# Output projection: token tiles 4 to 15 as six pairs of seven block products, with sums of w_out's blocks from a second load of it

**Profile.** One profiled execution on the slowest core, in us unless ns is written; L12 is line 12 of the kernel. 1 busy time (PEld: TensorE's weight loads), 2 busy tenths in 40 slices (PEclk: granted clock), 3 DMA queues, 4 the chain that ended last, 5 costly groups with the idle time before them and its releaser, 6 DMA issues. The chain is left out here.

```text
span 3362.6 us, 43705 instructions
## 1 busy us (share of the span) xinstructions
PE 3231.2 (96%) x16157; PEld 2632.0 (78%) x16157; DVE 1950.9 (58%) x2345; ACT 1240.3 (37%) x1871; POOL 1706.8 (51%) x1142
## 2 busy tenths in 40 slices
PE   5989999999999999999999999999999999898999
PEld 5767878888888778888878888888777788577887
DVE  8687355555555766793456555555758678355511
ACT  5323353333333443312343333333444312566511
POOL 5812856666666326542865556666523742244521
PEclk9999999999999999999999999999999999999999
DMA  6364111111111213323311111111212232425653
GB/s 233 115 132 133 51 52 56 50 50 50 54 52 50 94 44 125 119 101 134 113 60 48 53 50 50 50 54 52 94 48 103 94 122 99 178 79 181 209 149 105
DMA packets 156942, 309.90 MB, mean 92 GB/s; under 512 B 16752, under 2 KB 92016, under 8 KB 154112
## 3 DMA queue, kind: packets, MB, share of 16 engines
q1 hardware_dynamic: 140640, 265.88, 24.4%
q10 hardware_dynamic: 16160, 42.08, 3.3%
HBM read 234.98 MB, written 72.94 MB: 92 GB/s over the span
## 5 line engine op out<-in xcount | busy, mean ns | idle before, releaser
L2137 PE MATMUL ps_job<-AHL,WH 128*128 128x512 f32 x3072 | 951.6, 391 | 16.6 <-POOL WL L1531 10.0
L1531 POOL TENSOR_TENSOR WL<-WR,WH 128x1024 fp32r<-128x1024 f32 x170 | 427.0, 2512 | 770.8 <-ACT WH L1123 769.1
L2137 PEld LDWEIGHTS ps_job<-AHL,WH 128*128 128x128 f32 x3072 | 578.7, 189 | 141.2 <-POOL WL L1531 14.1
L2137 PE MATMUL ps_job<-AHL,WL 128*128 128x512 f32 x1536 | 599.8, 391 | 0.0
L1123 ACT CAST WH<-WR 128x1024 fp32r<-128x1024 f32 x214 | 225.0, 1052 | 752.7 <-PE ps_job L2137 509.3
L2137 PEld LDWEIGHTS ps_job<-AHL,WL 128*128 128x128 f32 x1536 | 289.8, 189 | 60.5
L1833 DVE SCALAR_TENSOR_TENSOR ps_job<-ps_job,RB 128x1024 f32<-128x1024 f32 (+1 forms) x80 | 79.9, 1017 | 405.6 <-PE ps_job L2137 396.1
L1592 POOL TENSOR_TENSOR OPS_L<-VS,OPS_H 128x1024 fp32r<-128x1024 f32 (+2 forms) x96 | 193.5, 2030 | 55.9 <-ACT OPS_H L1312 51.3
L2286 PE MATMUL ps_job<-OPS_H,WH 128*128 128x512 f32 x512 | 199.5, 390 | 0.7 <-POOL WL L1531 0.7
L2286 PE MATMUL ps_job<-OPS_L,WH 128*128 128x512 f32 x512 | 199.3, 389 | 0.0
L2286 PE MATMUL ps_job<-OPS_H,WL 128*128 128x512 f32 x512 | 199.3, 389 | 0.0
(11 more groups left out here) (535 smaller groups left out, 7209.3 us busy)
## 6 DMA issues: line engine op xcount, KB each, us to landing
WR<-in_wall SPq DMA_DIRECT2D x244, 512.0 KB, 3.3
fm_scratch<-VS ACTq DMA_DIRECT2D x32, 512.0 KB, 3.1
tm_scratch<-VS ACTq DMA_DIRECT2D x24, 512.0 KB, 2.7
s_Win<-in_x_chunk SPq DMA_DIRECT2D x8, 1024.0 KB, 7.9
s_U<-in_x_group SPq DMA_DIRECT2D x8, 1024.0 KB, 12.4
s_mt<-z_scratch SPq DMA_DIRECT2D x64, 128.0 KB, 4.6
prod_scratch<-s_Win SPq DMA_DIRECT2D x16, 512.0 KB, 2.6
X<-in_x_feat SPq DMA_DIRECT2D x2, 4096.0 KB, 15.8
```

Of the source, the lines that this page charges most:

```text
L1531: pool.tensor_tensor(dst, raw, src.bitcast(F32), ALU.subtract).then_inc(raw_free, 1)
L2137: last = pe.matmul(out, l, r, start=(k == 0 and i == 0), stop=(k == k_tiles - 1 and i == 2))
```

**Timings so far.**

| | us |
|---|---|
| median of 3 runs | 3364.89 |
| lowest, highest | 3364.85, 3367.53 |
| the profiled execution | 3364.18 |
| its span, first to last instruction | 3362.6 |
| mean granted clock of TensorE | 0.992 |

**Computes.**

```python
def second_block(x, norm_g, w_in, ..., w_out):
    h = split_columns(rms_norm(x, norm_g) @ w_in)
    att = chunk_band_attention(...)      # 256 features, times a gate
    ml = mlstm_chunkwise(...)            # 512 features, normalised, times a gate
    conv = causal_depthwise_conv(...)    # 256 features: layer norm, silu, times a gate
    mixed = jnp.concatenate([att, ml, conv], axis=-1)
    return x + mixed @ w_out             # (2048 x 1024) @ (1024 x 1024)
```

**Patch.** Tiles 1 to 3 stay as they are. Tiles 4 to 15 become six pairs (a, c) of two neighbouring tiles. Over a pair, `mixed` is a matrix of 2 x 2 blocks (two tiles by two halves of the features), and so is `w_out` (halves of the features by halves of the columns). Strassen's method in Winograd's form makes their product from seven block products where the plain way has eight. A block product is 4 x 3 = 12 matmuls of 128x512, so that a pair has 84 where it had 96.

What it needs besides:
- Four sums of `w_out`'s blocks, `T1` to `T4`. `w_out` is loaded a second time, 4 MB in rows of 4096 B, in two transfers that ACT issues as its first instructions in `finish`, into `o_tr`. DVE makes the sums there in place (four operations over 128x2048). ACT casts their high parts, `o_th` (eight over 128x1024), DVE subtracts for the low parts, `o_tl` (eight more).
- Four sums of the pair's blocks: three into `o_raw`, one in place into c (POOL), the high parts of the three (ACT, `o_sh`) and their low parts (POOL, `o_sl`).
- Sums of products on the way out: ACT keeps two products out of PSUM, DVE adds them to others.
- The loads are by pair: six blocks of `mixed` for each tile, the convolution's two blocks of both tiles into `o_mc`, the gates, and x. The four PSUM buffers change their part between pairs; x of the next pair is turned into the two buffers that the present pair does not use, between its third and fourth block product.

`mlstm_chunks` only keeps the addresses of two buffers, for the placing of the new ones. The diff, cut to what orders the work (the other functions that it calls are one to three instructions each, told above):

```diff
@@ finish: what is placed where @@
+FIRST_PAIR = 4
+N_OUT_PAIRS = (N_OT - FIRST_PAIR) // 2
...
+    tr = place("high", "o_tr", [P, KD, D])
+    t_l = nc.alloc_sbuf_tensor_at("o_tl", [P, KD, D], F32R, offset=high)
+    t_h = place("high", "o_th", [P, KD, D], F32R)
...
@@ sync @@
+            def load_rows(n):
+                for t in range(2):
+                    if n:
+                        sp.wait_ge(c_lo if t else s4_raw, n)
+                        if t == 0:
+                            sp.wait_ge(a_lo, n)
+                    else:
+                        sp.wait_ge(ml_done, FIRST_PAIR - 1 + t)
+                    sp.dma_start(m[:, t, 0:N_AM], by_tile(d["mixed"][0:N_AM, :, rows(tile_of(n, t))])).then_inc(ld_a[t], 16)
...
+            for c in range(2):
+                load(c + 2, c)
+                store(c)
+            load_conv(0)
+            load_rows(0)
+            load_x(0)
+            store(2)
+            load_conv(1)
+            load_x(1)
+            store(3)
+            for n in range(N_OUT_PAIRS):
+                if n:
+                    store_pair(n - 1)
+                if n + 1 < N_OUT_PAIRS:
+                    load_rows(n + 1)
+                if n + 2 < N_OUT_PAIRS:
+                    load_conv(n + 2)
+                    load_x(n + 2)
...
@@ scalar @@
+            for i, ks in enumerate((lower, upper)):
+                act.dma_start(tr[:, ks], d["w_out"][ks.start * P:ks.stop * P].rearrange("(k p) n -> p k n", p=P)).then_inc(ld_t[i], 16)
             act.preload_act_table_set("silu_and_others")
...
+            def first_high(n):
+                act.wait_ge(ld_a[0], 16 * (n + 1))
+                act.wait_ge(pgated, n + 1)
+                if n:
+                    act.wait_ge(q2, n)
+                else:
+                    act.wait_ge(y_done, FIRST_PAIR - 1)
+                act.copy(mh[0][:], m[:, 0]).then_inc(a_hi, 1)
+
+            def second_high(n):
+                act.wait_ge(wsum, 3 * n + 2)
+                if n:
+                    act.wait_ge(q4, n)
+                else:
+                    act.wait_ge(y_done, FIRST_PAIR)
+                act.copy(mh[1][:], m[:, 1]).then_inc(c_hi, 1)
...
+            def t_high(ks, i):
+                act.wait_ge(t_raw, i)
+                for k in range(ks.start, ks.stop):
+                    act.copy(t_h[:, k], tr[:, k]).then_inc(t_hi, 1)
+
+            conv_rows(2)
+            tile_high(2)
+            conv_rows(3)
+            tile_high(3)
+            pair_conv(0)
+            first_high(0)
+            t_high(lower, 2)
+            sums_high(0)
+            t_high(upper, 4)
+            last_sum_high(0)
+            pair_conv(1)
+            second_high(0)
+            for n in range(N_OUT_PAIRS):
...
@@ gpsimd @@
...
+                    pool.wait_ge(ml_done, FIRST_PAIR)
+                pool.tensor_tensor(m[:, :, N_AM:], by_tile(mc[:]), by_tile(zc), ALU.mult).then_inc(pgated, 1)
+                pool.wait_ge(pgated, n + 1)
+                pool.wait_ge(ld_a[0], 16 * (n + 1))
+                pool.wait_ge(ld_a[1], 16 * (n + 1))
+                if n:
+                    pool.wait_ge(sl_done, 2 * n)
+                pool.tensor_tensor(raw[:, 0], c[:, lower], c[:, upper], ALU.add).then_inc(wsum, 1)
+                pool.wait_ge(wsum, 3 * n + 1)
+                pool.tensor_tensor(c[:, lower], a[:, lower], c[:, lower], ALU.subtract).then_inc(wsum, 1)
+                pool.tensor_tensor(raw[:, 1], raw[:, 0], a[:, lower], ALU.subtract).then_inc(wsum, 1)
+                pool.wait_ge(a_hi, n + 1)
+                if n == 0:
+                    pool.wait_ge(y_done, FIRST_PAIR - 1)
+                else:
+                    pool.wait_ge(q2, n)
+                pool.tensor_tensor(ml[0][:], a, mh[0][:].bitcast(F32), ALU.subtract).then_inc(a_lo, 1)
+                pool.wait_ge(wsum, 3 * n + 3)
+                pool.tensor_tensor(raw[:, 2], a[:, upper], raw[:, 1], ALU.subtract).then_inc(s4_raw, 1)
+                pool.wait_ge(sh_done, 2 * n + 1)
+                pool.tensor_tensor(s_l[:, 0:2], raw[:, 0:2], s_h[:, 0:2].bitcast(F32), ALU.subtract).then_inc(sl_done, 1)
+                pool.wait_ge(sh_done, 2 * n + 2)
+                pool.tensor_tensor(s_l[:, 2], raw[:, 2], s_h[:, 2].bitcast(F32), ALU.subtract).then_inc(sl_done, 1)
+                pool.wait_ge(c_hi, n + 1)
+                pool.tensor_tensor(ml[1][:], c, mh[1][:].bitcast(F32), ALU.subtract).then_inc(c_lo, 1)
@@ vector @@
+            def t_low(ks):
+                for k in range(ks.start, ks.stop):
+                    dve.wait_ge(t_hi, k + 1)
+                    dve.tensor_tensor(t_l[:, k], tr[:, k], t_h[:, k].bitcast(F32), ALU.subtract).then_inc(t_lo, 1)
...
+            evict(0)
+            y11, y12, y21, y22 = (tr[:, ks, half(i)] for ks in (lower, upper) for i in range(2))
+            dve.wait_ge(ld_t[0], 16)
+            dve.tensor_tensor(y11, y12, y11, ALU.subtract).then_inc(t_raw, 1)
+            evict(1)
+            dve.wait_ge(ld_t[1], 16)
+            dve.wait_ge(t_raw, 1)
+            dve.tensor_tensor(y12, y22, y12, ALU.subtract).then_inc(t_raw, 1)
+            dve.wait_ge(t_raw, 2)
+            dve.tensor_tensor(y22, y22, y11, ALU.subtract).then_inc(t_raw, 1)
+            dve.wait_ge(t_raw, 3)
+            dve.tensor_tensor(y21, y21, y22, ALU.subtract).then_inc(t_raw, 1)
+            evict(2)
+            t_low(lower)
+            t_low(upper)
+            evict(3)
+            copy_x(0)
+            for n in range(N_OUT_PAIRS):
+                (a, u), (c, v) = ([sets[n % 2][t][:, i] for i in range(2)] for t in range(2))
+                dve.wait_ge(q2, n + 1)
+                dve.wait_ge(c1_kept, n + 1)
+                dve.tensor_tensor(a, a, c1[:], ALU.add).then_inc(c11_done, 1)
+                if n + 1 < N_OUT_PAIRS:
+                    copy_x(n + 1)
+                dve.wait_ge(q7, n + 1)
+                dve.wait_ge(u2_kept, n + 1)
+                dve.tensor_tensor(u2[:], c, u2[:], ALU.add).then_inc(u3_done, 1)
+                dve.wait_ge(q3, n + 1)
+                dve.wait_ge(p5_kept, n + 1)
+                dve.tensor_tensor(u, u, c1[:], ALU.add).then_inc(c12_done, 1)
+                dve.wait_ge(c12_done, n + 1)
+                dve.wait_ge(px_copied, 2 * n + 2)
+                y0, y1 = (halves(y[slot_of_pair(n, t)][:]) for t in range(2))
+                dve.tensor_tensor(y0, y0, sets[n % 2][0][:], ALU.add).then_inc(padd, 1)
+                dve.wait_ge(q4, n + 1)
+                dve.wait_ge(u3_done, n + 1)
+                dve.tensor_tensor(sets[n % 2][1][:], sets[n % 2][1][:], u2[:, None, :].to_broadcast([P, 2, HD]), ALU.add).then_inc(c2_done, 1)
+                dve.wait_ge(c2_done, n + 1)
+                dve.tensor_tensor(y1, y1, sets[n % 2][1][:], ALU.add).then_inc(padd, 1)
@@ tensor @@
-            for c in range(1, N_OT):
+            for c in range(1, FIRST_PAIR):
...
+            left = {"W11": (0, lower), "W12": (0, upper), "S3": (1, lower), "W22": (1, upper)}
+            right = {"B11": (lower, 0, False), "B21": (upper, 0, False), "B22": (upper, 1, False),
+                     "T1": (lower, 0, True), "T3": (lower, 1, True), "T4": (upper, 0, True), "T2": (upper, 1, True)}
+
+            def turn_pair(n):
+                for t in range(2):
+                    pe.wait_ge(ld_px[t], 16 * (n + 1))
+                    if n >= 2:
+                        pe.wait_ge(padd, 2 * (n - 2) + t + 1)
+                    elif n == 1:
+                        pe.wait_ge(px_copied, t + 1)
+                    else:
+                        pe.wait_ge(xs_copied, FIRST_PAIR - 1 + t)
+                    turn(sets[n % 2 if n else 1][t], x[:, t]).then_inc(p_turned, 1)
+
+            def one(p, out, start=True, stop=True):
+                l, r = RIGHT[p]
+                ks, i, is_sum = right[r]
+                rh, rl = (t_h, t_l) if is_sum else (wh, wl)
+                if l in left:
+                    s, at = left[l]
+                    lh, ll = mh[s][:, at], ml[s][:, at]
+                else:
+                    lh, ll = s_h[:, SUM_AT[l]], s_l[:, SUM_AT[l]]
+                for k in range(HK):
+                    for j, (w, b) in enumerate(((lh, rh), (ll, rh), (lh, rl))):
+                        last = pe.matmul(out, w[:, k], b[:, ks.start + k, half(i)], start=start and k == 0 and j == 0,
+                                         stop=stop and k == HK - 1 and j == 2, skip_group_check=True)
+                return last

+            turn_pair(0)
+            for n in range(N_OUT_PAIRS):
+                (a, u), (c, v) = ([sets[n % 2][t][:, i] for i in range(2)] for t in range(2))
+                pe.wait_ge(a_lo, n + 1)
+                if n:
+                    pe.wait_ge(px_copied, 2 * n + 1)
+                else:
+                    pe.wait_ge(add_done, FIRST_PAIR - 1)
+                one(1, u, stop=False).then_inc(q1, 1)
+                one(2, a).then_inc(q2, 1)
+                pe.wait_ge(sl_done, 2 * n + 1)
```

(69 more changed lines are left out.)

118 lines of the change are left out of this document (89 added, 29 removed).

**Outcome.** New time over old: 1.0013, so close to no change.

The changed kernel takes 3370.7 us (median of 20 runs, 3367.7 to 3376.3); the kernel before, in as many runs beside it, 3366.89 (3363.6 to 3370.6). The ratio is 1.0013, with an interval from 1.0007 to 1.0019: slower by 2.4 to 6.4 us, less than the 0.2% that were set as the bound for a difference. The forecast was 3373, 8.3 us over the profile of before, with the range 3357 to 3381.

The account below looks back on a forecast made before the run. TensorE alone was taken to bound the stage from the barrier at 3177.5 us on. -16.4 + 1.3 + 8.6 + 9.6 + 5.2 = +8.3 on 3364.18 gave 3372.5 profiled, 3373 us at the median; range 3357 to 3381.

Parts of the forecast that it names:

- A: At tile 2, its loads alternate packets with w_out's large ones, so TensorE is late by 8.6 us.
- B: At the first pair, DVE's eight w_out subtractions alternate with POOL's work and delay the first product by 9.6 us.
- What is removed: In the six pairs, 12 fewer matmuls each, 2.73 us a pair: -16.4 us.
- the end: Behind the last product, two additions instead of one: +1.3 us.
- the pair loop: In steady state nothing makes TensorE wait, with 6.3 us of cover on the path through the loads: 0.
- Nearly all 64 large ones pass before its last: On each DMA engine, w_out's 64 large packets nearly all precede tile 2's last packet: 10.2 us.
- the low part of tile 2 thus waits for the block sum: At tile 2, POOL's low part waits for DVE's earlier-started block sum (to 3196.6) and ends at 3199.0.
- rival 2: At the first pair, DVE and POOL proceed side by side or DVE slips through, no delay: 3361 us, chance 0.14.
- E: After the TensorE gaps at tile 2 and the first pair, the clock drops to 0.50: 2.6 us twice, +5.2.
- Rival 1: At tile 2, DMA engines share by bytes, so TensorE doesn't wait: 3362 us, chance 0.14.
- rival 3: Neither tile 2 nor the first pair is late, TensorE simply does fewer matmuls: 3350 us, chance 0.08.

Follow-up runs that it names:

- e1: Changed kernel with w_out's second load issued behind tile 2's convolution rows instead of ahead of everything; 3369.79 us, 1.0015 to the kernel before.
- e2: Changed kernel with one added wait: POOL starts the first pair's low part only after DVE's eight low parts of w_out's sums; 3359.78 us.
- e4: Changed kernel reordered: ACT casts w_out's sums before the first pair's rows, DVE makes four low parts and copies tile 3's x earlier; 3355.96 us.
- e7: e5 with pairs beginning at tile 6 instead of 4, so five pairs and two more plain tiles; 3351.64 us, 0.9961 to the kernel before.
- e8: e5 with POOL making the first pair's low part of the rows ahead of the three sums instead of behind them; 3355.61 us.
- e5: Changed kernel with w_out's second load behind tile 2's convolution, and its sums cast and subtracted whole, in order of need; 3355.56 us.
- e3: Changed kernel with w_out's second load issued as eight transfers in rows of 512 B instead of 4096 B; 3380.17 us, 1.0043 to the kernel before.

**Why the prediction was right, and where not.**

The direction is right, and the mechanisms A and B are both there, shown by the chain after, by e1 (A) and by e2 and e4 (B). The size is less so: of the 8.3 us that were forecast the stage shows 5.3, and the medians 3.8. A was forecast 3.9 too high, B 1.1 too low. That 3370.7 lies so near to 3373 is in part luck, for the kernel before ran 2.0 us slower beside the result (3366.89) than in the three runs from which the forecast started (3364.89). Term by term:

- **What is removed, the end, the pair loop**: -16.4, +1.3 and 0, as forecast. A pair takes 20.80 us; the last two additions 1.24 and 1.22. e7 confirms the sum of these where nothing else is in the way.
- **A, tile 2** (8.6, and 2.6 of clock): measured 7.3 with the clock, where 11.2 were forecast. This is the term that was mis-sized, at two of its steps. "Nearly all 64 large ones pass before its last" left out that SP's packets had a head start: from 3181 to 3183 us 479 packets of SP had passed against 10 of ACT, so that the convolution came 1.6 us earlier than forecast (12.74 against 14.36 us behind the first transpose). And "the low part of tile 2 thus waits for the block sum" did not happen in this execution: POOL began 0.07 us earlier, and DVE waited. (In e2's profile, where the program up to there is the same, the block sum began 0.44 us ahead of the low part. The low part took 4.05 us and ended last, as forecast, and tile 2 lost 4.98 + 1.34 in gaps, 1.97 - 0.87 and 13.18 - 10.90, together 9.7.) The wait that did end last, x's load, the forecast had not priced at all; SP's x stands behind its rows in the same queue and shares with w_out for longer.
- **B, the first pair** (9.6, and 2.6 of clock): measured 13.3 where 12.2 were forecast. The place, the cause and the releaser are as told; the copy of tile 3's x ended 23.8 us after the end of tile 2's products, not 22.2. That DVE and POOL hold one another up there, which rival 2 doubted, is shown by e2.
- **E, the clock**: 0.50 after both gaps, as forecast, for 4.3 and 3.9 us instead of 5 to 6; 2.3 and 2.1 us of loss instead of 2.6 each. This is contained in the two sums above.
- **The rivals' prices.** Rival 1 gave 3362 to a change without A. e1 comes nearest to that, and takes 3369.79; but w_out lands 5.5 us later there (21.2 against 15.7), so rival 1's own case, no A with the load in its place, was not run, and its price stays open. What e1 does show is a condition that the forecast left out: it hung B on the end of tile 2's products alone, but the same chain also hangs on w_out's landing, and whichever is later counts. Taking B away alone was worth about what was forecast: 12.0 by rival 2, 13.2 by e4's stage, 10.0 by e2's. And rival 3's 3350 was not reached by any kernel with six pairs here.

In step with the forecast, tile 2's wait and the first pair's, with their clock, are all that is lost: 20.4 us by the stage, 23.4 by the forecast. What stays open is how near a kernel with six pairs can come to 169.9; the best, e8, is 4.2 over it.

**What to carry to other kernels.**

A new block of one-time work is not paid where it stands in the code but at the first place where its last product is needed: follow the chain from its load to that place before pricing any single wait, and price the waits that are left anew when one is taken away (e1). Beside a large load, small rows on another queue got one packet for each large one; a load that is wanted first should have landed before the large one is issued (tile 2's gate took 3.9 us in e1, 12.3 in the change). Where two engines hold one another up, a wait that lets one finish can be faster than none (e2). Room in time was worth more by the stages than a finer order (172.7 in e7 against 175.8 and 174.1 in e5 and e8), though the runs don't tell these three apart.

**What the runs showed of the hardware that was not expected.**

- An engine that issues transfers can stand still at the issue while its queue is at work; that the queue was full is likely, and not shown. ACT's eight transfers of 1024 rows took 19.42 us to issue in e3, the first two 0.5 and 0.7. In the changed kernel the same befell SP: its store of tile 0, issued beside w_out's load, took 6.03 us to issue (0.35 before), and so its loads for tile 3 came at 3189.19, 8.7 us after the first transpose (3.0 before).
- POOL suffers from DVE as much as DVE from POOL: 3.2 to 3.3 us instead of 1.29 for a sum, 4.4 instead of 2.4 for a low part (e5). DVE's additions with an input in PSUM kept their time: 1.21 us in e5, from 3217.11 us on, in the middle of that low part.
